# Row sums of squares exchanged by small DMAs instead of a TensorE product, and a new order of the first weight loads

**Profiler page.** How to read it: one execution, slowest core, us unless ns; L and a number is a source line. 1 busy time by engine, 2 the same in 40 slices (tenths; PEclk the granted TensorE clock), 3 DMA queues, 4 the chain that set the end, 5 groups by cost and what they waited for, 6 DMA issues and landing times.

```text
span 938.2 us, 16037 instructions; the slowest of 8 cores (936.7 to 938.2 us)
## 1 busy us (share of the span) xinstructions
PE 918.3 (98%) x4579; PEld 436.4 (47%) x4670; DVE 588.3 (63%) x992; ACT 426.5 (45%) x1103; POOL 430.5 (46%) x376
## 2 busy tenths in 40 slices
PE   7999999999999999999999999999999999999997
PEld 4554444444444444444444444444444444444443
DVE  3575787968778786886845455463545644555435
ACT  4263554363463535445264354544545355353312
POOL 6333435553443454435546463543535535355342
PEclk9999999999999999999999999999999999999999
DMA  8998353395244143425969434144243333431142
GB/s 174 184 199 226 112 147 129 100 166 180 68 154 116 69 135 112 158 68 120 228 157 191 137 113 135 70 134 112 97 129 111 119 86 119 108 136 45 57 147 112
DMA packets 61878, 120.98 MB, mean 129 GB/s; under 512 B 6608, under 2 KB 35536, under 8 KB 61792
## 3 DMA queue, kind: packets, MB, share of 16 engines
q1 hardware_dynamic: 52880, 103.04, 35.9%
q0 software_dynamic: 8912, 16.91, 12.2%
HBM read 103.28 MB, written 33.55 MB: 146 GB/s over the span
## 4 chain that ended last, share of the span: by engine, by line
PE 93%; DVE 2%; issue 2%; DMA 1%; ACT 1%; POOL 0%; DVEq 0%; POOLq 0%; ACTq 0%
PE psG L444 56%; PE psO L588 21%; PE psG L545 12%; PE psG L558 2%; PE psG L588 1%; DMA Win<-win 1%; DVE tmpw L799 1%; ACT xs L624 1%; DMA ring<-x 1%; POOL small L956 0%; PE psG L522 0%; DVE hT L733 0%; ACT tmpo L699 0%; PE psG L567 0%; PE psG L488 0%
## 5 line engine op out<-in xcount | busy, mean ns | idle before, releaser
L444 PE MATMUL psG<-hT,Win 128*128 128x512 bf16 (+1 forms) x2533 | 564.9, 376 | 4.4 <-DMA Win<-win 0.9
L444 PEld LDWEIGHTS psG<-hT,Win 128*128 128x128 bf16 x2592 | 250.6, 98 | 284.9 <-issue 3.8
L992 POOL TENSOR_TENSOR ring<-ring,tmpo 128x1024 f32<-128x1024 f32 x60 | 147.9, 2465 | 83.7 <-DVE tmpo L921 83.6
L699 ACT ACTIVATE tmpo<-psO 128x1024 f32<-128x1024 f32 x60 | 61.3, 1021 | 123.1 <-PE psO L588 123.0
L588 PE MATMUL psO<-Wout,yT 128*128 128x512 bf16 x504 | 115.1, 379 | 0.4
L986 POOL TENSOR_TENSOR small<-small 128x1 f32<-128x1 f32 x64 | 42.8, 668 | 156.9 <-DVE small L897 154.0
L545 PE MATMUL psG<-Wv,hT 128*128 128x512 bf16 x504 | 112.5, 379 | 0.6 <-DVE tmpa L852 0.2
L624 ACT ACTIVATE xs<-ring,small 128x256 bf16<-128x256 f32 x224 | 93.5, 498 | 26.1 <-POOL small L956 26.1
L588 PE MATMUL psO<-Win,yT 128*128 128x512 bf16 x450 | 103.8, 379 | 0.7
L672 ACT ACTIVATE vbuf<-psG,small 128x512 bf16<-128x512 f32 x64 | 46.3, 773 | 119.3 <-DVE small L837 119.3
L981 POOL TENSOR_TENSOR yT<-tmpa,tmps 128x512 bf16<-128x512 f32 x64 | 80.6, 1270 | 32.8 <-DVE tmps L843 32.4
(11 more groups left out here) (87 smaller groups left out, 780.7 us busy)
## 6 DMA issues: line engine op xcount, KB each, us to landing
ring<-x SPq DMA_DIRECT2D x72, 512.0 KB, 5.9
ring<-x SPq DMA_DIRECT2D x224, 128.0 KB, 3.9
x<-ring SPq DMA_DIRECT2D x32, 512.0 KB, 3.1
out<-ring SPq DMA_DIRECT2D x31, 512.0 KB, 2.8
Win<-win POOLq DMA_DIRECT2D x8, 512.0 KB, 14.0
Win<-winz POOLq DMA_DIRECT2D x8, 512.0 KB, 14.5
Wout<-wout POOLq DMA_DIRECT2D x4, 512.0 KB, 24.3
Wv<-winv POOLq DMA_DIRECT2D x4, 512.0 KB, 16.0
```

Source lines behind the costliest of these rows:

```text
L444: i = e.matmul(out=dst, lhsT=Win[:, slot, dk, :], rhs=rhs[:, dk, :], start=(dk == 0), stop=(dk == 7))
L699: e.activation(out=tmpo[nOut[s] % 2][:, :], in_=pso(k, j), func=AF.Square, scale=RD, accum_out=c_pss(k, j)).then_inc(a_po, 1)
L992: e.tensor_tensor(out=x_in[:, :], in0=x_in[:, :], in1=tmpo[n % 2][:, :], op=ALU.add).then_inc(g_add, 1)
```

**Timings so far.**

| | before |
|---|---|
| median of 3 runs | 940.74 us (939.75 to 941.66) |
| profiled execution, its own time | 939.73 us |
| its span, slowest core (all cores) | 938.2 us (936.7 to 938.2) |
| granted TensorE clock, all cores | 0.996 to 0.999 |
| TensorE matmuls busy | 918.3 us, 98% |
| VectorE (DVE) busy | 588.3 us, 63% |
| ScalarE (ACT) busy | 426.5 us, 45% |
| GpSimd (POOL) busy | 430.5 us, 46% |
| share of TensorE in the chain that ended last | 93% |

**Task.**

```python
EPS = 1e-6
def rmsnorm(x, g):
    return x * lax.rsqrt(jnp.mean(x * x, axis=-1, keepdims=True) + EPS) * g

def even_layer(h, w_in, conv_w, pool_w, pool_scale, w_out):   # w_in: 1024 x 3072
    xa, gb, gc, za, xp, zp = split(h @ w_in)                  # six times 512 columns
    ya = gb * causal_conv3(gc * xa, conv_w) * silu(za)
    yb = multiscale_pool(xp, pool_w, pool_scale) * silu(zp)   # windows 2, 4, 8, 16
    return concat(ya, yb) @ w_out                             # 1024 x 1024

def odd_layer(h, w_in, ln_g, ln_b, w_s, b_s, w_out):          # w_in: 1024 x 3072
    u, v, z = split(h @ w_in)
    v = layernorm(v, ln_g, ln_b)
    sv = einsum('hts,bnshc->bnthc', tril(w_s), chunks_of_128(v)) + b_s
    return (u * sv * silu(z)) @ w_out

for i in range(2):
    x = x + rmsnorm(layer[i](rmsnorm(x, pre_norm[i])), post_norm[i])
```

**Change tried.** The TensorE product, its matrix and its PSUM turn are gone. For each pair of 128-row blocks of tiles 2 to 15, ScalarE issues a DMA that stores the 128x8 partial sums to a scratch tensor in DRAM (step ss), and later in the list, after that store has landed, a DMA that reads them back so that each partition has all four partial sums of its row (step sl). DVE adds the four (var), and GpSimd adds EPS in an operation of its own ahead of the power. The steps var and pre, and some of sq, have other places in the list. At the beginning, GpSimd issues the first weight load ahead of the first norm, and the fourth (w0 0,3) directly after the second; pre of block 1 comes ahead of sq of block 2; TensorE runs the first half of the first products ahead of the turn of block 2, with four dummy products fewer, and the waits on the constants move.

```diff
--- before.py
+++ after.py
@@ -18,7 +18,7 @@
 EPS = 1e-6
 RD = 1.0 / 32
 NA = 112
-NA2 = 256
+NA2 = 128
 RING = 6
 NPE = 2
 
@@ -37,9 +37,9 @@
 
 
     st = [("ldp", 0, 0), ("ldp", 0, 1), ("ldp", 0, 2), ("ldp", 0, 3), ("ldp", -1, 0),
-          ("sq", 0, 0), ("var", 0, 0), ("w0", 0, 0), ("sq", 0, 1), ("var", 0, 1), ("w0", 0, 1), ("pre", 0, 0), ("sq", 0, 2), ("var", 0, 2),
-          ("pre", 0, 1), ("tr", 0, 0), ("sq", 0, 3), ("var", 0, 3), ("tr", 0, 1), ("pre", 0, 2),
-          ("pre", 0, 3), ("tr", 0, 2), ("tr", 0, 3), ("w0", 0, 3), ("w0", 0, 4),
+          ("w0", 0, 0), ("sq", 0, 0), ("var", 0, 0), ("sq", 0, 1), ("var", 0, 1), ("w0", 0, 1), ("w0", 0, 3), ("pre", 0, 0), ("pre", 0, 1),
+          ("sq", 0, 2), ("var", 0, 2), ("tr", 0, 0), ("sq", 0, 3), ("var", 0, 3), ("tr", 0, 1), ("pre", 0, 2),
+          ("pre", 0, 3), ("tr", 0, 2), ("tr", 0, 3), ("w0", 0, 4),
           ("sq", -1, 0), ("var", -1, 0), ("pre", -1, 0), ("wx", 0, 0), ("plw", 0, 0), ("w0", 0, 2), ("wx", 0, 1), ("w0", 0, 6), ("w0", 0, 7),
           ("w0", 0, 5), ("wx", 0, 2), ("w0", 0, 9), ("w0", 0, 10)]
     for k in range(NB):
@@ -85,26 +85,26 @@
 
             st += head
             st += [("A", k, 0), ("B", k, 0), ("out", p, 0), ("pvar", p, 0), ("conv", k, 0), ("pst", p, 0)] + mid1
-            st += [("A", k, 1)] + nxt(("sq", 0), ("sq", 1)) + [("conv", k, 1), ("out", p, 1), ("pvar", p, 1)]
-            st += [("pst", p, 1)] + mid2 + [("B", k, 1)] + nxt(("ssum", 0), ("var", 0), ("sq", 2))
-            st += [("A", k, 2)] + nxt(("sq", 3), ("pre", 0), ("pre", 1)) + [("out", p, 2), ("pvar", p, 2), ("conv", k, 2)]
-            st += [("pst", p, 2)] + mid3 + nxt(("tr", 0)) + [("B", k, 2)] + nxt(("ssum", 1), ("var", 1), ("tr", 1))
+            st += [("A", k, 1)] + nxt(("sq", 0), ("sq", 1), ("ss", 0)) + [("conv", k, 1), ("out", p, 1), ("pvar", p, 1)] + nxt(("sl", 0))
+            st += [("pst", p, 1)] + mid2 + [("B", k, 1)] + nxt(("var", 0), ("sq", 2))
+            st += [("A", k, 2)] + nxt(("sq", 3), ("ss", 1), ("pre", 0), ("pre", 1)) + [("out", p, 2), ("pvar", p, 2), ("conv", k, 2)] + nxt(("sl", 1))
+            st += [("pst", p, 2)] + mid3 + nxt(("tr", 0)) + [("B", k, 2)] + nxt(("var", 1), ("tr", 1))
             st += [("A", k, 3)] + nxt(("pre", 2), ("pre", 3), ("tr", 2), ("tr", 3), ("gm", 0))
             st += [("out", p, 3), ("pvar", p, 3), ("conv", k, 3), ("pst", p, 3), ("B", k, 3)]
         elif layer_of(k) == 0:
             st += head
-            st += [("A", k, 0)] + nxt(("sq", 0), ("sq", 1))
-            st += [("B", k, 0)] + prv(("out", 0)) + nxt(("ssum", 0), ("var", 0)) + prv(("pvar", 0)) + [("conv", k, 0)]
-            st += prv(("pst", 0)) + mid1
+            st += [("A", k, 0)] + nxt(("sq", 0), ("sq", 1), ("ss", 0))
+            st += [("B", k, 0)] + nxt(("sl", 0)) + prv(("out", 0), ("pvar", 0)) + [("conv", k, 0)]
+            st += prv(("pst", 0)) + mid1 + nxt(("var", 0))
             st += [("A", k, 1)] + nxt(("pre", 0), ("pre", 1)) + [("conv", k, 1)]
             st += prv(("out", 1), ("pvar", 1)) + nxt(("sq", 2)) + prv(("pst", 1)) + mid2
             if k == 2:
                 st += [("mask", 2, 0)]
             if k == NT - 1:
                 st += [("wuz", k, h) for h in range(3)]
-            st += [("B", k, 1)] + nxt(("sq", 3), ("tr", 0))
-            st += [("A", k, 2)] + nxt(("ssum", 1), ("var", 1), ("tr", 1))
-            st += prv(("out", 2), ("pvar", 2)) + [("conv", k, 2)] + [("setup1", 2, 0), ("setup2", 2, 0)] * (k == 2)
+            st += [("B", k, 1)] + nxt(("sq", 3), ("ss", 1), ("tr", 0))
+            st += [("A", k, 2)] + nxt(("sl", 1), ("tr", 1))
+            st += prv(("out", 2)) + nxt(("var", 1)) + prv(("pvar", 2)) + [("conv", k, 2)] + [("setup1", 2, 0), ("setup2", 2, 0)] * (k == 2)
             st += prv(("pst", 2)) + mid3 + nxt(("pre", 2), ("pre", 3)) + [("B", k, 2)]
             if k == NT - 1:
                 st += [("wuz", k, h) for h in range(3, 6)]
@@ -119,31 +119,31 @@
             st += head
             st += [("V", k, 0), ("vn", k, 0), ("V", k, 1), ("vn", k, 1), ("V", k, 2), ("vn", k, 2)]
             st += [("out", p, 0), ("pvar", p, 0), ("pst", p, 0)] + mid1
-            st += [("V", k, 3), ("vn", k, 3)] + nxt(("sq", 0)) + [("H", k, 0), ("out", p, 1), ("pvar", p, 1)] + nxt(("sq", 1))
+            st += [("V", k, 3), ("vn", k, 3)] + nxt(("sq", 0)) + [("H", k, 0), ("out", p, 1), ("pvar", p, 1)] + nxt(("sq", 1), ("ss", 0))
             st += [("S", k, 0), ("yh", k, 0), ("pst", p, 1)] + mid2 + [("wout1", k, 0)]
-            st += [("S", k, 1), ("H", k, 1), ("yh", k, 1), ("wout1", k, 1)] + nxt(("sq", 2))
-            st += [("S", k, 2), ("H", k, 2), ("yh", k, 2), ("wout1", k, 2)] + nxt(("ssum", 0), ("var", 0), ("sq", 3))
+            st += [("S", k, 1), ("H", k, 1)] + nxt(("sl", 0)) + [("yh", k, 1), ("wout1", k, 1)] + nxt(("sq", 2))
+            st += [("S", k, 2), ("H", k, 2), ("yh", k, 2), ("wout1", k, 2)] + nxt(("var", 0), ("sq", 3), ("ss", 1))
             st += [("out", p, 2), ("pvar", p, 2)] + nxt(("pre", 0), ("pre", 1)) + [("pst", p, 2)] + mid3 + [("wout1", k, 3)]
-            st += [("S", k, 3), ("H", k, 3), ("yh", k, 3)] + nxt(("tr", 0), ("ssum", 1), ("var", 1))
-            st += [("S", k, 4), ("H", k, 4), ("yh", k, 4)] + nxt(("tr", 1), ("pre", 2), ("pre", 3))
-            st += [("S", k, 5), ("H", k, 5), ("yh", k, 5)] + nxt(("tr", 2))
-            st += [("out", p, 3), ("pvar", p, 3)] + nxt(("tr", 3), ("gm", 0)) + [("pst", p, 3)]
-            st += [("S", k, 6), ("H", k, 6), ("yh", k, 6)]
+            st += [("S", k, 3), ("H", k, 3), ("yh", k, 3)] + nxt(("tr", 0), ("sl", 1))
+            st += [("S", k, 4), ("H", k, 4), ("yh", k, 4)] + nxt(("tr", 1), ("var", 1))
+            st += [("S", k, 5), ("H", k, 5), ("yh", k, 5)] + nxt(("pre", 2), ("pre", 3), ("tr", 2))
+            st += [("out", p, 3), ("pvar", p, 3)] + nxt(("tr", 3)) + [("pst", p, 3)]
+            st += [("S", k, 6), ("H", k, 6), ("yh", k, 6)] + nxt(("gm", 0))
             st += [("S", k, 7), ("H", k, 7), ("yh", k, 7)]
         else:
             st += head
             st += [("V", k, 0), ("vn", k, 0)] + nxt(("sq", 0))
-            st += [("V", k, 1), ("vn", k, 1)] + nxt(("sq", 1))
-            st += [("out", p, 0), ("pvar", p, 0), ("pst", p, 0)] + mid1 + [("V", k, 2), ("vn", k, 2)]
-            st += [("V", k, 3), ("vn", k, 3)] + nxt(("ssum", 0), ("var", 0)) + [("out", p, 1), ("pvar", p, 1)]
+            st += [("V", k, 1), ("vn", k, 1)] + nxt(("sq", 1), ("ss", 0))
+            st += [("out", p, 0), ("pvar", p, 0), ("pst", p, 0)] + mid1 + [("V", k, 2), ("vn", k, 2)] + nxt(("sl", 0))
+            st += [("V", k, 3), ("vn", k, 3)] + nxt(("var", 0)) + [("out", p, 1), ("pvar", p, 1)]
             st += [("H", k, 0), ("pst", p, 1)] + mid2 + [("S", k, 0), ("yh", k, 0)] + nxt(("pre", 0))
-            st += [("S", k, 1), ("H", k, 1), ("yh", k, 1)] + nxt(("pre", 1))
-            st += [("S", k, 2), ("H", k, 2), ("yh", k, 2)] + nxt(("tr", 0), ("sq", 2))
-            st += [("out", p, 2), ("pvar", p, 2)] + nxt(("tr", 1), ("sq", 3)) + [("pst", p, 2)] + mid3
+            st += [("S", k, 1), ("H", k, 1), ("yh", k, 1)] + nxt(("pre", 1), ("sq", 2))
+            st += [("S", k, 2), ("H", k, 2), ("yh", k, 2)] + nxt(("tr", 0), ("sq", 3), ("ss", 1))
+            st += [("out", p, 2), ("pvar", p, 2)] + nxt(("tr", 1)) + [("pst", p, 2)] + mid3
             st += [("ldr", k, 2), ("ldr", k, 3)] * last
-            st += [("S", k, 3), ("H", k, 3), ("yh", k, 3)] + nxt(("ssum", 1), ("var", 1))
-            st += [("S", k, 4), ("H", k, 4), ("yh", k, 4)] + nxt(("pre", 2))
-            st += [("S", k, 5), ("H", k, 5), ("yh", k, 5)] + nxt(("pre", 3), ("tr", 2))
+            st += [("S", k, 3), ("H", k, 3), ("yh", k, 3)] + nxt(("sl", 1))
+            st += [("S", k, 4), ("H", k, 4)] + nxt(("var", 1)) + [("yh", k, 4)]
+            st += [("S", k, 5), ("H", k, 5), ("yh", k, 5)] + nxt(("pre", 2), ("pre", 3), ("tr", 2))
             st += ([("out", p, 3), ("pvar", p, 3)] + nxt(("tr", 3), ("gm", 0)) + [("pst", p, 3)]) * (not last)
             st += [("S", k, 6), ("H", k, 6), ("yh", k, 6)]
             st += [("S", k, 7), ("H", k, 7), ("yh", k, 7)]
@@ -180,6 +180,7 @@
     winz_d = dt("winz", [16, 128, 8, 128], F32, kind="ExternalInput").ap()
     wout_d = [dt(f"wout{l}", [D, D], F32, kind="ExternalInput").ap() for l in range(2)]
     x1_d = dt("x1", [TOK, D], F32, kind="Internal").ap()
+    ss_d = dt("ss", [2 * (NB - NPE), 32, 4, 8], F32, kind="Internal").ap()
     out_d = dt("out", [TOK, D], F32, kind="ExternalOutput").ap()
 
     es = ExitStack()
@@ -218,6 +219,7 @@
         gpo = sb("gpo_sb", [128, 2, D], F32)
         cst = sb("cstA", [128, NA], F32)
         cst2 = sb("cst2_sb", [128, NA2], F32)
+        gat = sb("gat", [128, 2, 4, 8], F32)
         onesf = sb("onesf", [128, 128], F32)
         cterm = sb("cterm", [128, 8, 128], F32)
         wsT = sb("wsT_bf", [128, 8, 128], BF16)
@@ -231,6 +233,8 @@
 
         s_cst, s_blk, s_wst, s_bsb, s_plw = [
```

(55 more changed lines are left out.)

**Estimate beforehand.** TensorE, busy for 98% of the span, was taken to bound the kernel. From 940.7 us, 4.3 us for the exchange products and 2.2 us for the beginning were subtracted, giving 934.2 us, range 930.5 to 940.0 us.

**After the run.** Run time went up by 5.0%.

| | before | after |
|---|---|---|
| median of 7 runs | 940.74 us | 986.02 us |
| the same without slow executions | 940.25 us | 986.01 us |
| ratio of the times, 95% interval | | 1.0502 (1.0479 to 1.0525) |
| span of the profiled execution, slowest core | 938.2 us | 984.5 us |
| granted TensorE clock, same core | 0.996 | 0.979 |

A forecast was written before the change was run, and what follows sets the result against it.

The forecast's parts named there:

- The exchange product: First term, main part: each of 28 products costs about 0.14 us of TensorE; 3.9 to 5.6 us gained, 4.3 us taken.
- the 3.6 us of 128 KB loads: Small DMAs: 128 KB loads landed in 3.6 us before the change, so 4 KB should land sooner.
- a step of 3.4 us: Exchange: 16 matmuls or more (3.4 us) lie between store and read, and again ahead of the sum.
- The DMAs themselves, their issue and their traffic: Added work: 56 small DMAs issued by ScalarE, busy for 45%, lie beside TensorE; no time put down for them.
- The strongest way to the other side: ScalarE and DVE wait for small DMAs behind big ones; 0.4 us per exchange, 11.2 us lost, 945.4 us; slower: chance 0.11.
- The beginning gains 2.2 us: Second term, kernel start: load issued at about 2.4 instead of 8.33 us, so hT sets the start; gain 2.2 us.

**Why the prediction was wrong.**

A gain of 6.5 us was forecast, and a loss of 45.8 us was measured. The main cause is that three exchanges met large weight loads and had a transfer that landed 16 to 19 us after its issue, where the forecast counted on 3.4 us; with these loads moved elsewhere the loss shrank by 32.7 us. Point by point:

1. *The exchange product costs about 0.14 us of TensorE, 28 of them some 4 us.* Right. At each of two products that are gone, the following TensorE groups came 0.14 us nearer to their old times (late by 4.39, then 4.25, then 4.11 us). By that figure 3.9 us are gained and lie inside the total.

2. *The small DMAs land sooner than the 3.6 us of 128 KB loads, and a step of 3.4 us between store, read and sum hides them.* This step failed, and it is the main cause. The 3.6 us came from a stretch of 100 to 140 us in which no weights are loaded. Three times in the kernel, three or four loads of 1 MB of float32 weights each are fetched while an exchange is in flight, and there the store or the read took 16.0, 19.0 and 18.2 us by the starts of what waited for them, against 2.07 us for a store issued ahead of the loads. ScalarE and DVE wait in order, so everything behind them stopped too: PSUM halves stayed taken, the output path stood still, and TensorE was idle for 9.8, 10.2, 5.2 and 5.5 us. With only the weight loads moved to places without an exchange, the changed kernel took 953.3 us instead of 986.0 us, so the three meetings cost 32.7 us. With one group of the loads moved by two tiles, its stall moved with it from 216 to 323 us, at unchanged size.

   The Trainium skill says in "DMA: Bandwidth & Descriptors", section "Issuing engines are not separate DMA queues", that transfers started by different engines run on the same 16 DMA engines and interleave. The trace agrees: a store from ScalarE's own queue took 15.97 and 18.2 us while GpSimd's loads ran, 8 to 9 times the 2.07 us without them. The same page, section "Queues, rings and completion order", adds that a DMA's semaphore increment lands only after every earlier write of that DMA engine, across its queues. No run here shows that rule at work, and the trace doesn't need it: the few bytes themselves moved late. None of the first store's 132 packets moved in the 6.2 us behind its issue, and the last of them moved less than 1 us before the read went out. Why they come that late on a queue of their own, and whether the amount, the conversion to bf16 or the queue of the weight loads does it, is not shown.

3. *The DMAs themselves, their issue and their traffic, cost nothing that counts.* Right in the main. With all 56 DMAs issued in place but nothing waiting for their data, the kernel took 948.2 us and TensorE never waited for more than 1.22 us behind the beginning. The issue time can have a share in the 6.1 us of point 6, and no more.

4. *The strongest way to the other side: the exchanges cost 0.4 us each, 945.4 us in the end.* The mechanism was the right one, engines that wait in order and PSUM halves that stay taken, and its size was not. The 0.4 us came from no row and was spread evenly over 28 exchanges. Three of them paid about 11 us each, and between the stalls at 216 and 477 us TensorE didn't wait at all.

5. *The beginning gains 2.2 us, since the first weights are issued earlier.* This failed too. With the new beginning alone the kernel took 942.2 us, 2.0 us more than before. The first weights were issued 5.64 us earlier and took 12.90 us instead of 8.07 us. Between 2 and 8 us the DMA engines moved 246 GB/s before the change and 249 GB/s with the load added, as means of the cores, so what it got was taken from other transfers, the rows of tile 0 among them. That left 0.8 us of gain for the first products, and the granted clock took it back: on five of eight cores it was 0.53 to 0.85 from 16 to 22 us, against 1.00 before, and the first 16 products took 3.3 to 3.6 us instead of 1.91 us.

6. *Moving var and pre later in the list is free.* It was not said, but it was assumed, since nothing was put down for it. With the exchange taken out of the waits, the kernel was still 6.1 us above the one with only the new beginning (948.2 against 942.2 us). Compared by the starts of the same products in the two traces, 5.7 us of their difference of 7.3 us arise between 460 and 533 us, in tile 8 and the start of tile 9, where the last rows of hT come later than TensorE wants them: waits of 0.98, 1.22 and 0.90 us, and a granted clock of 0.76 to 0.83 for 9 us behind them. Which of the moved steps, the additional GpSimd operation, the issue time or the later place of the TensorE product in that run makes up those 6.1 us was not taken apart.

7. *The clock.* No word of the forecast had it. When TensorE came back after 9.8 us without work, it was granted 0.52 of full speed, near the lower level of 1.2 GHz, for the next 3.4 us, and 0.50 for 4.7 us after the second stall:

```profile
206.40:216.10 9.70, 0.00 (x0) 0.64 0.85 161
216.10:219.50 3.40, 3.38 (x9) 0.52 0.08 34
219.50:221.00 1.50, 1.50 (x9) 1.00 0.67 273
...
476.80:481.50 4.70, 4.69 (x12) 0.50 0.62 151
```

   These are windows of TensorE (span, busy, granted clock, DMA share, GB/s). Sixteen products of 128x512 took 5.20 and 6.25 us instead of 3.62 us, so the clock adds 1.6 and 2.6 us to the two stalls.

The sum, from the medians of the runs: new beginning 2.0 us, new order and issue 6.1 us, the three meetings with weight loads 32.7 us; 986.0 - 940.2 = 45.8 us leaves 5.0 us. That remainder includes the gain of 3.9 us, so some 9 us of smaller waits for landings go with it. They are argued from the difference only, and executions of one kernel differ by 2 to 3 us. A part is seen in the odd layer, where TensorE waits 0.23 to 0.45 us for ScalarE once a tile, at the products with wsT, which the kernel without waits for the data does not show.

**What to carry to other kernels.**

A short DMA that an in-order engine waits for costs, wherever it meets heavier traffic, what it takes in that stretch and not in the quiet one. Look up the landing times of other DMAs in each stage where it will be in flight, above all beside large weight loads; here the kernel before already showed 16.2 us against 3.6 us for the same 128 KB row load. If such an exchange stands on the way, keep the large loads out of its window, and weigh it against a TensorE product of 0.14 us, whose readers wait for no DMA. Even with the weight loads out of the way the exchange kernel stayed 13.1 us slower here.

**What the runs showed of the hardware that was not expected.**

- A store of 4 KB let its reader go after 2.07 us at a quiet place, after 4.15 us beside eight row loads of 128 KB, and after 15.97 us behind four loads of 1 MB float32 each; a read of 16 KB landed 19.0 us after its issue.
- The store's packets, on a queue of its own, were late themselves: none in the first 6.2 us, then 132 spread over some 10 us, against 1 us for all of them at a quiet place.
- In the one case seen, the large loads did not slow what was issued ahead of them: a store issued 0.94 us before the first winz load was not late, the read issued 1.13 us after it was.
- Idle times of TensorE of about 10 us were followed by 3.4 to 4.7 us at a granted clock of 0.50 to 0.52. Much shorter ones can be too: 1.22 and 0.90 us, close together, were followed by 0.76 and 0.83.
